# Attention steps in pairs on TensorE, projection work dealt in rows, and the relative bias as a factor in SBUF

## The edit

The 144 steps of a head are taken two at a time on TensorE: scores of both, a part of projection work (`fill`), weighted values of the two steps before, and another part. `slot_table` deals the work in rows: each odd step and the even one behind it get one row, either two quarters or halves of a unit, one `ss`, or one transpose of the output. A head has 72 rows. The bias table is exponentiated once on ScalarE, and VectorE multiplies the exponentials in `pt` by it, where before it added the table to the scores in PSUM; the weighted values wait for it instead of the exponential. On ScalarE the logarithm of `ss` moves to one step later, and both its operations stand around the exponential of the same step.

```diff
--- before.py
+++ after.py
@@ -44,7 +44,7 @@
         "v_sgl", "v_xcb", "v_u", "v_na2", "v_um", "v_hh", "v_ylb", "d_ylb0", "d_ylb1", "d_ylb2",
         "d_wh0", "d_wh1", "v_one", "v_sgb", "p_z", "v_zf", "v_zq", "p_ss", "a_ln", "a_rq", "v_qk",
         "p_vg", "v_vv", "v_gf", "a_th", "v_g1", "v_gg",
-        "p_s", "v_b", "a_exp", "p_pv", "v_acc", "a_acc", "v_rd", "v_ot", "v_ss", "v_tq", "v_tq2", "g_q", "g_r", "v_yb", "p_y", "v_ye",
+        "p_s", "a_bt", "v_b", "a_exp", "p_pv", "v_acc", "a_acc", "v_rd", "v_ot", "v_ss", "v_tq", "v_tq2", "g_q", "g_r", "v_yb", "p_y", "v_ye",
         "d_yat0", "d_yat1", "d_wo", "d_mixc0", "d_mixc1", "d_xr0", "d_xr1", "p_o", "v_o", "d_or0", "d_or1",
         "d_sgb"]
 
@@ -72,51 +72,31 @@
     return h * NST + sum(4 * ORDER[x] + 4 for x in range(p + 1)) - 1
 
 
-def plan(wide_from):
-
-
-
-    units = [("qk", u) for u in range(16)] + [("vg", w) for w in range(16)]
-    squares = []
+def slot_table():
+
+
+
+    rows = []
+    for u in range(16):
+        rows.append([("qk", u, 0, 4), ("qk", u, 4, 8)])
+        if u >= 1:
+            rows.append([("ss", u - 1)])
+    for w in range(16):
+        rows += [[("vg", w, 0, 4), ("vg", w, 4, 8)], [("vg", w, 8, 12), ("vg", w, 12, 16)]]
+        if w == 0:
+            rows.append([("ss", 15)])
     due = sorted(((last_step(p) + YLAG[p]) % NST, p) for p in range(8))
     slot, turn = {}, {}
-    cur, done, ready = None, 0, 0
-    for i in range(NST):
-        each = 2 if has_bias(i) else (4 if i >= wide_from else 3)
-        if cur is None and due and due[0][0] <= i and i >= ready:
+    for i in range(1, NST, 2):
+        inside = bool(rows) and rows[0][0][0] == "vg" and rows[0][0][2] == 8
+        if due and due[0][0] <= i and not inside:
             turn[i] = due.pop(0)[1]
-            ready = i + 1
             continue
-        if cur is None and squares and squares[0][1] <= i and i >= ready and not has_bias(i):
-            slot[i] = ("ss", squares.pop(0)[0])
-            ready = i + 1
-            continue
-        if cur is None and units and i >= ready and len(squares) < 2:
-            cur, done = units.pop(0), 0
-        if cur is None:
-            continue
-        left = 8 - done
-        if has_bias(i) and left <= each:
-            each = left - 1
-        if each <= 0:
-            continue
-        n = min(each, left)
-        f = 1 if cur[0] == "qk" else 2
-        slot[i] = (cur[0], cur[1], f * done, f * (done + n))
-        done += n
-        if done == 8:
-            if cur[0] == "qk":
-                squares.append((cur[1], i + 3))
-            cur, ready = None, i + 1
-    return None if units or squares or due or cur else (slot, turn)
-
-
-def slot_table():
-    for wide_from in range(NST, -1, -1):
-        found = plan(wide_from)
-        if found:
-            return found
-    assert False
+        if rows:
+            for x, job in enumerate(rows.pop(0)):
+                slot[i + x] = job
+    assert not rows and not due and max(slot) < NST
+    return slot, turn
 
 
 SLOT, TURN = slot_table()
@@ -532,49 +512,65 @@
                 take(b, "a_exp", 0)
             freed.clear()
 
-            for g in range(NG + 2):
+            def scores(g):
+                h, i = divmod(g, NST)
+                qc, kb = STEPS[i]
+                c0 = c0_of(qc, kb)
+                b = (g % 2) * 2
+                if i == 0:
+                    e.wait_ge(sem["v_qk"], 16 * (h + 1))
+                if g >= 2:
+                    e.wait_ge(sem["a_exp"], g - 1)
+                e.matmul(ps[:, b, c0:512], kT[h % 2][0:64, kb * 128:(kb + 1) * 128], qT[h % 2][0:64, qc * 512 + c0:(qc + 1) * 512], start=True, stop=True)
+                e.matmul(ps[:, b + 1, c0:512], kT[h % 2][64:128, kb * 128:(kb + 1) * 128],
+                         qT[h % 2][64:128, qc * 512 + c0:(qc + 1) * 512], start=True, stop=True).then_inc(sem["p_s"], 1)
+
+            def fill(g):
+                h, i = divmod(g, NST)
+                job = SLOT.get(i, ("",)) if h < 7 else ("",)
+                if g in Y_STEP:
+                    turn_y(Y_STEP[g])
+                elif job[0] == "qk":
+                    unit_qk(h + 1, job[1], job[2], job[3])
+                elif job[0] == "ss":
+                    unit_ss(h + 1, job[1])
+                elif job[0] == "vg":
+                    unit_vg(h + 1, job[1], job[2], job[3])
+
+            def weighted(f):
+                h, i = divmod(f, NST)
+                qc, kb = STEPS[i]
+                t = 8 * h + CHUNK_OF[i]
+                if has_bias(i):
+                    e.wait_ge(sem["v_b"], BIAS_BEFORE[f + 1])
+                e.wait_ge(sem["a_exp"], f + 1)
+                if i == 0:
+                    e.wait_ge(sem["v_vv"], 16 * (h + 1))
+                    if h < 2:
+                        e.wait_ge(sem["v_one"], h + 1)
+                for j in range(max(0, kb - 4 * qc), 4):
+                    for comp in range(2):
+                        a = j * 2 + comp
+                        if kb == 0 and t and a in (0, 3):
+                            e.wait_ge(sem["v_acc"], 2 * (t - 1) + 1 + a // 3)
+                        elif kb == 0 and t and a == 6:
+                            e.wait_ge(sem["a_acc"], t)
+                        o0 = (a % 3) * 129
+                        r = e.matmul(ps[:, 4 + a // 3, o0:o0 + 129], pt[f % NPT][:, comp, j * 128:(j + 1) * 128], Vh[h % 2][:, kb, 0:129],
+                                     start=(kb == 0 and a % 3 == 0), stop=(kb == 4 * qc + j), skip_group_check=True)
+                r.then_inc(sem["p_pv"], 1)
+
+
+            for g in range(0, NG + 2, 2):
                 if g < NG:
-                    h, i = divmod(g, NST)
-                    qc, kb = STEPS[i]
-                    c0 = c0_of(qc, kb)
-                    b = (g % 2) * 2
-                    job = SLOT.get(i, ("",)) if h < 7 else ("",)
-                    if job[0] == "ss":
-                        unit_ss(h + 1, job[1])
-                    if i == 0:
-                        e.wait_ge(sem["v_qk"], 16 * (h + 1))
-                    if g >= 2:
-                        e.wait_ge(sem["a_exp"], g - 1)
-                    e.matmul(ps[:, b, c0:512], kT[h % 2][0:64, kb * 128:(kb + 1) * 128], qT[h % 2][0:64, qc * 512 + c0:(qc + 1) * 512], start=True, stop=True)
-                    e.matmul(ps[:, b + 1, c0:512], kT[h % 2][64:128, kb * 128:(kb + 1) * 128],
-                             qT[h % 2][64:128, qc * 512 + c0:(qc + 1) * 512], start=True, stop=True).then_inc(sem["p_s"], 1)
-                    if g in Y_STEP:
-                        turn_y(Y_STEP[g])
-                    elif job[0] == "qk":
-                        unit_qk(h + 1, job[1], job[2], job[3])
-                    elif job[0] == "vg":
-                        unit_vg(h + 1, job[1], job[2], job[3])
+                    scores(g)
+                    scores(g + 1)
+                    fill(g)
                 if g >= 2:
-                    f = g - 2
-                    h, i = divmod(f, NST)
-                    qc, kb = STEPS[i]
-                    t = 8 * h + CHUNK_OF[i]
-                    e.wait_ge(sem["a_exp"], f + 1)
-                    if i == 0:
-                        e.wait_ge(sem["v_vv"], 16 * (h + 1))
-                        if h < 2:
-                            e.wait_ge(sem["v_one"], h + 1)
-                    for j in range(max(0, kb - 4 * qc), 4):
-                        for comp in range(2):
-                            a = j * 2 + comp
-                            if kb == 0 and t and a in (0, 3):
-                                e.wait_ge(sem["v_acc"], 2 * (t - 1) + 1 + a // 3)
-                            elif kb == 0 and t and a == 6:
-                                e.wait_ge(sem["a_acc"], t)
-                            o0 = (a % 3) * 129
-                            r = e.matmul(ps[:, 4 + a // 3, o0:o0 + 129], pt[f % NPT][:, comp, j * 128:(j + 1) * 128], Vh[h % 2][:, kb, 0:129],
-                                         start=(kb == 0 and a % 3 == 0), stop=(kb == 4 * qc + j), skip_group_check=True)
-                    r.then_inc(sem["p_pv"], 1)
+                    weighted(g - 2)
+                    weighted(g - 1)
+                if g < NG:
+                    fill(g + 1)
 
 
             e.wait_ge(sem["d_wo"], 32)
@@ -697,6 +693,9 @@
                     e.wait_ge(sem["v_g1"], m - 1)
                 e.activation(out=th[m % 2][:], in_=gf[m % NGF][:], func=AF.Tanh, scale=0.5).then_inc(sem["a_th"], 1)
 
+
+            e.wait_ge(sem["v_set"], 9)
+            e.activation(out=biasT[:], in_=biasT[:], func=AF.Exp).then_inc(sem["a_bt"], 1)
             for u in range(16):
                 ln(0, u)
                 rsq(0, u)
@@ -709,22 +708,19 @@
                     if t >= 2:
                         e.wait_ge(sem["v_ot"], 4 * (t - 1))
                     e.activation(out=accs[t % 2][:, 774:1032], in_=ps[:, 6, 0:258], func=AF.Copy).then_inc(sem["a_acc"], 1)
-                h, i = divmod(g, NST)
```

(43 more changed lines are left out.)

## The program it belongs to

```python
h = rms_norm(x, norm_gain); z = h @ w_in                     # S=4096, D=1024, D_IN=6144
x_lru, g_lru, zq, zk, zv, g_att = split(z)
y_lru = rg_lru(causal_depthwise_conv(x_lru)) * silu(g_lru)
q = rms_norm(zq); k = rms_norm(zk)                           # per head (8), per component (2), 64 wide
s1 = q1 @ k1.T * scale + bias;  s2 = q2 @ k2.T * scale + bias   # bias = rel_bias[t5_buckets(qpos - kpos)], shared by both
p1 = softmax(where(causal, s1, -1e30)); p2 = softmax(where(causal, s2, -1e30))
att = (p1 - lam * p2) @ v                                    # v is 128 wide per head
att = rms_norm(att, subln_gain) * (1 - lam_init)
out = x + concat(y_lru, att * silu(g_att)) @ w_out
```

## Where the time went without the edit

| | |
|---|---|
| time, median of 3 | 2438.94 us (2436.5 to 2472.89) |
| profiled execution: its own time | 2440.0 us |
| its span, slowest core | 2438.4 us (cores 2430.0 to 2438.4) |
| TensorE busy | 2112.4 us, 87% |
| ScalarE busy | 1606.7 us, 66% |
| VectorE busy | 1363.9 us, 56% |
| 1000 to 1210 us, one head's length of steps | TensorE 187.4, ScalarE 155.2, VectorE 118.5 of 210 us; granted clock 0.97 |
| 2055 to 2200 us, mostly the last head | TensorE 130.8, ScalarE 128.1, VectorE 67.0 of 145 us |
| TensorE idle, 620 to 2150 us, longest in total | before scores on ScalarE's exponentials 49.7 us; before `ss` on VectorE's L863 31.4 and L919 24.6 us; before `vg` on L893 27.4 us |

### Its profile

The page is one execution under the profiler, slowest core; times in us unless marked ns, Lnnn a source line. Parts: engine busy times, 40 slices in busy tenths (PEclk is TensorE's granted clock), DMA queues, the critical chain, the costliest instruction groups (busy, mean ns, idle before and its releaser), DMA issues.

```text
span 2438.4 us, 52119 instructions; the slowest of 8 cores (2430.0 to 2438.4 us)
## 1 busy us (share of the span) xinstructions
PE 2112.4 (87%) x16914; PEld 1197.8 (49%) x16914; DVE 1363.9 (56%) x3298; ACT 1606.7 (66%) x2116; POOL 151.0 (6%) x282
## 2 busy tenths in 40 slices
PE   2689899759889889889988988998899888989999
PEld 1333333336456446545644654564465456554444
DVE  2668788875556555555655555565555556353121
ACT  2777777635776777777677777777777777992000
POOL 1110000000000100100010010001000000000000
PEclk8889999979999999999999999999999999999999
DMA  6552111001000200200020010001000000433665
GB/s 145 174 67 42 31 33 33 27 14 19 6 6 8 21 8 8 23 6 6 8 21 8 8 23 3 8 8 21 8 6 8 4 8 8 75 99 109 230 228 181
DMA packets 102928, 106.54 MB, mean 44 GB/s; under 512 B 53731, under 2 KB 87948, under 8 KB 102668
## 3 DMA queue, kind: packets, MB, share of 16 engines
q1 hardware_dynamic: 45772, 69.13, 8.9%
q0 software_dynamic: 52288, 17.30, 6.9%
q10 hardware_dynamic: 4608, 16.78, 1.7%
HBM read 86.93 MB, written 33.57 MB: 49 GB/s over the span
## 4 chain that ended last, share of the span: by engine, by line
PE 60%; DVE 17%; issue 12%; ACT 7%; DMA 2%; DVEq 1%; ACTq 0%; POOL 0%; SPq 0%; POOLq 0%
PE ps L575 13%; PE ps L548 11%; PE ps L493 10%; PE ps L511 10%; PE ps L597 9%; DVE zf L863 3%; ACT pt L725 3%; PE ps L438 3%; DVE ps L1006 2%; DVE gf L893 2%; PE ps L502 2%; DVE uu L822 1%; PE ps L459 1%; DVE uu L814 1%; ACT a L675 1%
## 5 line engine op out<-in xcount | busy, mean ns | idle before, releaser
L725 ACT ACTIVATE pt<-ps 128x1024 bf16<-128x1024 f32 (+3 forms) x1152 | 1074.9, 957 | 311.9 <-PE ps L549 171.2
L575 PE MATMUL ps<-Vh,pt 128*128 128x129 bf16 x8448 | 690.3, 223 | 6.9 <-ACT accs L711 2.5
L575 PEld LDWEIGHTS ps<-Vh,pt 128*128 128x128 bf16 x8448 | 547.7, 99 | 191.8 <-issue 99.7
L548 PE MATMUL ps<-qT,kT 64*128 64x512 bf16 (+3 forms) x1152 | 431.6, 375 | 59.6 <-ACT pt L725 56.7
L549 PE MATMUL ps<-qT,kT 64*128 64x512 bf16 (+3 forms) x1152 | 434.6, 377 | 0.0
L511 PE MATMUL ps<-wvg,xT 128*128 128x256 bf16 x2048 | 282.4, 275 | 31.3 <-DVE gf L893 27.4
L493 PE MATMUL ps<-xT,wqk 128*128 128x512 bf16 x1024 | 296.6, 395 | 14.5 <-ACT rq L686 7.3
L1006 DVE TENSOR_TENSOR ps<-ps,biasT 128x512 f32<-128x512 f32 (+1 forms) x312 | 184.2, 595 | 159.9 <-PE ps L549 158.5
L511 PEld LDWEIGHTS ps<-wvg,xT 128*128 128x128 bf16 x2048 | 174.7, 98 | 123.7 <-issue 103.8
L597 PE MATMUL ps<-wo,mixc 128*128 128x512 bf16 x1024 | 221.3, 379 | 0.1
L548 PEld LDWEIGHTS ps<-qT,kT 64*128 64x128 bf16 x1152 | 106.9, 93 | 209.3 <-issue 118.3
(11 more groups left out here) (100 smaller groups left out, 2166.3 us busy)
## 6 DMA issues: line engine op xcount, KB each, us to landing
xa<-x SPq DMA_DIRECT2D x16, 1024.0 KB, 6.0
mixc<-mixscr SPq DMA_DIRECT2D x8, 2048.0 KB, 11.4
xres<-x SPq DMA_DIRECT2D x32, 512.0 KB, 7.3
out<-ores ACTq DMA_DIRECT2D x32, 512.0 KB, 5.3
mixscr<-ylb SPq DMA_DIRECT2D x64, 128.0 KB, 1.8
mixscr<-yat SPq DMA_DIRECT2D x64, 128.0 KB, 1.8
wl<-w_in POOLq DMA_DIRECT2D x16, 256.0 KB, 6.2
wqk<-w_in POOLq DMA_DIRECT2D x16, 256.0 KB, 7.2
```

What stands on the lines that cost most here:

```text
L548: e.matmul(ps[:, b, c0:512], kT[h % 2][0:64, kb * 128:(kb + 1) * 128], qT[h % 2][0:64, qc * 512 + c0:(qc + 1) * 512], start=True, stop=True)
L575: r = e.matmul(ps[:, 4 + a // 3, o0:o0 + 129], pt[f % NPT][:, comp, j * 128:(j + 1) * 128], Vh[h % 2][:, kb, 0:129], start=(kb == 0 and a ...
L725: e.activation(out=pt[g % NPT][:, :, c0:512], in_=ps[:, b:b + 2, c0:512], func=AF.Exp).then_inc(sem["a_exp"], 1)
```

## A guess before measuring

TensorE was taken as the bound in heads 0 to 6, ScalarE's exponentials in the last. From 2439 us, minus 115 for pairing, plus 60 for new waits, minus 5 for the bias: about 2380, stated as 2384, range 2335 to 2425.

## On the chip

New time over old: 0.973, so faster.

The kernel after takes 2371.4 us (median of 4 runs, 2370.4 to 2372.5); its ratio to the kernel before is 0.973, 95% interval 0.9718 to 0.9743. In some executions the cores of one die ran at a lower granted clock and took longer; the ratios leave these executions out.

The account below looks back on a forecast made before the run.

Parts of the forecast that it names:

- The rows' term: Work dealt in rigid rows: TensorE's new waits, 155 us for 112 units, against some 100 us of present waits; about 60 lost.
- the pairs' term: Score matmuls: entering and leaving costs about 0.1 + 0.1 us, paid once for two steps, 576 times in all; saves 115 us.
- The wait of the sum of squares: TensorE, one pair's weighted values behind its projection: eviction, square and hand-overs take some 1.7 us; waits about 0.8 us.
- The wait of the second scores: Next pair, after the norm's logarithm and exponential around an exponential where TensorE has 2 us of work: another 0.6 us or so.
- The bias: Leaves the path from scores to exponentials; helps mostly the last head and narrow steps, for perhaps 5 us.
- The last head: No projections beside it, ScalarE's exponentials set the pace; with narrow steps, gets most of the bias change's perhaps 5 us.
- The rival of the forecast: Rows cost 3 us per unit, VectorE's queue being held by waits for exponentials; ends near 2500 us; chance of slower 0.09.

## Review

### Why the time was foreseen and its reasons were not

**The number.** 2384 us with a range of 2335 to 2425 was forecast, and 2371.4 measured. The forecast was a sum of three terms: 115 us saved by pairing, 60 us lost by the rigid rows, 5 us for the bias. The sum came near; the terms did not, and that the time fell into the range is in good part luck. The rows' term had the wrong sign, the pairs' term was too large and was more than given back on the rows, and what pairs and factor are worth turned out to hang on the rest.

**The main cause is the dealing of the projection work in rows, which alone is enough for the whole gain.** On single steps and with the bias still added in PSUM, it took the kernel from 2438 to 2362 us (ratio 0.9689, 0.967 to 0.9708). With it went two smaller moves that were not timed by themselves: TensorE's sum of squares behind the scores of its step, and the norm's logarithm a step later on ScalarE. All three changes together give 0.973, 66 us. The factor alone gives 0.9989. Pairing gives about 55 us on the old dealing (2434.6 us with the factor alone, 2379.4 us with factor, pairs and the two smaller moves), but costs about 15 us on the rows: with rows and factor, single steps have a ratio of 0.9668 (0.9652 to 0.9684) and pairs 0.973 (0.9718 to 0.9743). And where pairs and factor are in place, the rows add only 8 to 9 us (0.9766 without them, 0.973 with them). So pairs and rows each remove much of the same loss, and do not add up: what share of the 66 us belongs to each depends on which is taken first.

**What the rows mend.** The old plan left 21 steps of each head without projection work, 18 of them in runs of 9, 3 and 6 neighbours, the first of these across the narrow steps at the diagonal, and it put a transposition and a sum of squares into neighbouring steps, through one bank of PSUM. The rows leave 24 steps without work, but never two in a row. In one place of the kernel before where empty steps and two neighbouring jobs meet, TensorE waited 0.31, 0.20, 0.23, 0.46 and 1.68 us, and its matmuls then took 0.6 instead of 0.39 us for some 6 us: the granted clock was at 1.2 instead of 2.4 GHz. Summed over the attention in stretches of 10 us, the shortfall of the granted clock, (1 - clock) x 10 us, was 39 us before and 5 us with the rows alone; TensorE's idle time fell from 181 to 147 us. The two parts, 34 and 34 us, are most of the 82 us by which the attention of the two traces differs (1641 and 1559 us), if TensorE is the bound wherever its clock is low. In seven kernels the clock goes with the dealing (26 to 43 us of shortfall with the old plan, 5 to 17 us with the rows). How much of the gain it is by itself was not isolated: with pairs and factor in place the rows cut the shortfall from 26 to 12 us, and the time by only 8 to 9 us. The Trainium skill, page "TensorE: Matmul & The Clock Gate", section "What's actually happening", says that the throttled state is the default and activity releases it; the trace agrees: in each of the 18 places of the attention before where the clock fell, TensorE had just been idle for a larger part of the time than its average. The forecast took the clock as given and read the rows as nothing but a rigidity.

**The saving of the pairs: right for one pair, too large as a sum, wrong as time.** The step was that entering and leaving the two 64-row score matmuls costs 0.1 us each and is halved. From start to start a pair of steps indeed went from 1.74 to 1.54 us beside the same projection work, where its second scores did not wait. But the scores waited for an exponential 202 times in the 576 pairs, and between two kernels that differ only in the pairing TensorE's busy time fell by 48 us, not by the 115 us of the forecast. The Trainium skill, page "TensorEngine Tiling (Array Packing)", section "Key Properties", states that changing the tiling mode drains the engine; the trace agrees, at about 0.1 us for each change. And the step assumed that the time follows TensorE's work. In a pair the second scores need the bank that the last exponential of the pair before frees, and between the two scores TensorE has no other work to do: its waits for exponentials there rose from 56.7 us before to 121.4 us after (131.3 us on the core whose trace lacks matmuls), where rows and factor in single steps have 9.1 us. Some 46 of the 121.4 us went, and 51 us of the time with them, when the norm's two operations on ScalarE were cut to an eighth. They stand around an exponential in a pair where TensorE has only about 2 us of work; whether it is this place or their length was not told apart.

**The wait of the sum of squares: misread.** It was forecast at 0.8 us, as if a unit's sum of squares stood in the row right behind it. What stands there is that of the unit before, and it waits only for the bank of PSUM that the unit just projected leaves: 0.25 us in the place read, from 843.36, when the 16 weighted-value matmuls of 0.92 us had run, to 843.61. The wait of the second scores, forecast at about 0.6 us, was 0.63 and 0.50 us there: right in these places. The two together were put at 60 us lost net and laid on the rows; the wait of the second scores belongs to the pairs.

**The bias: a term that depends on the others.** 5 us were forecast. Alone it is 2 to 3 us, on rows in single steps about 5 us (ratios 0.9689 and 0.9668, whose intervals overlap), on rows in pairs 43 us (2414.4 without, 2371.4 us with it). In pairs, TensorE hangs on the exponentials, and the addition in PSUM delays them: ScalarE waited 177.7 us for VectorE there. Taking VectorE's addition off a path is worth little until the path binds.

**The last head.** It was to gain from the factor. It lost 3.4 us (142.1 to 145.5 us), and that is the pairs: in single steps with rows and factor it takes 141.5 us.

**The rival of the forecast**, that rows cost 3 us per unit through VectorE's queue, did not come: with pairs and factor in place the rows gained 8 to 9 us, and TensorE waited only 16.0 us in all for VectorE's multiplication in the bias steps.

### What to carry to other kernels

When an engine at 87% is the bound, ask in which stretches it is not: a plan that spreads side work so that no two neighbouring steps are without it, with room between two jobs through one buffer, gave more here than pairing the steps to save 0.2 us on each pair (75 us for the rows alone, 55 us for the pairs on the old dealing). Grouping two steps of a loop to save switches also takes slack from the engine that frees the buffers; price both before taking it. And changes made together must be timed apart: here the best kernel has two of the three, and one of the three has a value from 2 to 43 us according to what else is in place.

### What the runs showed of the hardware

Two score matmuls on the two halves of the rows start within 0.01 us of each other and occupy TensorE as one: 0.23 us from one such couple to the next (843.92 to 844.15), and about 0.1 us more on the way to a matmul of 128 rows. In the place shown, the lower level of the clock came after a stretch with idle gaps of 0.2 to 1.7 us among matmuls, and not after one long standstill, and slowed the matmuls for some 6 us. In the attention of the kernel before the clock fell to it 18 times, with the rows alone once.
